# Attention in a two-layer step kernel: the copies of turned probabilities shared between ScalarE and VectorE

### What is the reference?

```python
def fox_prompt(q, k, v, logf):
    b, s = q.shape[:2]
    nb = s // Q_BLOCK                      # 1024 // 128 = 8 blocks of queries
    f_cum = jnp.cumsum(logf, axis=1).transpose(0, 2, 1)
    ...
    def block(args):
        i, q_i, f_i = args
        sc = jnp.einsum('bqhd,bkhd->bhqk', q_i, k).astype(jnp.float32) * scale
        sc = sc + (f_i[..., :, None] - f_cum[..., None, :])
        q_pos = i * Q_BLOCK + jnp.arange(Q_BLOCK)
        sc = jnp.where(k_pos[None, :] <= q_pos[:, None], sc, -jnp.inf)
        p = jax.nn.softmax(sc, axis=-1).astype(v.dtype)
        return jnp.einsum('bhqk,bkhd->bqhd', p, v)
    ...
```

### Which lines change?

Before, ScalarE copied every round of both heads, one after the other, and one counter `pt_sbuf` told TensorE of all of them. After, ScalarE copies the rounds of the pair's first head (e = 0) and VectorE those of the second (e = 1), each with a counter of its own. VectorE copies round 0 of step k-1 behind the first head's row maximum of step k, and round 1 behind the second head's. TensorE waits for the counter of the head whose tile it turns into, and for both ahead of the products with the values.

```diff
-        pt_sbuf = sem("pt_sbuf")
+        pt_sbuf = [sem(f"pt_sbuf{e}") for e in range(2)]
...
-                        wait(pe, pt_sbuf, n - 1)
+                        wait(pe, pt_sbuf[e], n // 2)
...
                     if q % 4 == 0:
-                        pe.wait_ge(pt_sbuf, ROUNDS[k] - 2 * (qb // 4 - q // 4))
+                        for e in range(2):
+                            pe.wait_ge(pt_sbuf[e], ROUNDS[k] // 2 - (qb // 4 - q // 4))
...
             def turned(k):                                   # ScalarE
                 qb = BLOCKS[k % NB]
                 for r in range(qb // 4 + 1):
                     w = min(4, qb + 1 - 4 * r) * P
-                    for e in range(2):
-                        n = rounds[0]
-                        act.wait_ge(pt_psum, n + 1)
-                        wait(act, o_done, k)
-                        A(PTS[e][:, r * 512:r * 512 + w], G[e][:, 2, 0:w], ACT.Copy).then_inc(pt_sbuf, 1)
-                        rounds[0] = n + 1
+                    act.wait_ge(pt_psum, ROUNDS[k] - 2 * (qb // 4 - r) - 1)
+                    wait(act, o_done, k)
+                    A(PTS[0][:, r * 512:r * 512 + w], G[0][:, 2, 0:w], ACT.Copy).then_inc(pt_sbuf[0], 1)
...
+            def turned(k, r):                                # VectorE
+                qb = BLOCKS[k % NB]
+                if r <= qb // 4:
+                    w = min(4, qb + 1 - 4 * r) * P
+                    dve.wait_ge(pt_psum, ROUNDS[k] - 2 * (qb // 4 - r))
+                    wait(dve, o_done, k)
+                    nc.vector.tensor_copy(PTS[1][:, r * 512:r * 512 + w], G[1][:, 2, 0:w]).then_inc(pt_sbuf[1], 1)
...
                     TS(FMX[:, 1, i:i + 1], FMX[:, 0, i:i + 1], -1.0, None, ALU.mult).then_inc(sc_ready, 1)
+                    if k:
+                        turned(k - 1, e)
...
+            for r in range(2):
+                turned(STEPS - 1, r)
             result(STEPS - 2)
```

More of the change, by code:

```diff
@@ L1491, in _ @@
             values_turned(NW - 1, 0)
-            rounds = [0]
             act.wait_ge(w_lo, U_OE + SLOTS)
```

### What did one profiled run look like?

One profiled execution on the slowest core, in us unless ns is written; L12 is line 12 of the kernel. 1 busy time (PEld: TensorE's weight loads), 2 busy tenths in 40 slices (PEclk: granted clock), 3 DMA queues, 4 the chain that ended last, 5 costly groups with the idle time before them and its releaser, 6 DMA issues.

```text
span 2725.3 us, 41420 instructions
## 1 busy us (share of the span) xinstructions
PE 2582.0 (95%) x16810; PEld 2464.0 (90%) x16810; DVE 1224.2 (45%) x1491; ACT 670.2 (25%) x942; POOL 886.0 (33%) x554
## 2 busy tenths in 40 slices
PE   5999977999999999999998999879999999999996
PEld 4999954559999999999997999779999999999996
DVE  5889975442533333333336200462533333333335
ACT  4311244441321111111123222221321111111121
POOL 2766631002333333333332221422333333333330
PEclk9999978999999999999999999889999999999998
DMA  3877878983111111111111212512111111111111
GB/s 141 300 270 255 298 278 299 325 290 109 39 47 47 46 46 46 46 46 46 46 52 31 105 47 71 175 51 101 32 55 46 46 46 46 46 46 46 46 42 62
DMA packets 123878, 287.10 MB, mean 105 GB/s; under 512 B 20181, under 2 KB 24150, under 8 KB 123258
## 3 DMA queue, kind: packets, MB, share of 16 engines
q1 hardware_dynamic: 86746, 170.86, 17.7%
q10 hardware_dynamic: 36736, 113.72, 13.7%
q0 software_dynamic: 288, 1.05, 0.1%
HBM read 263.38 MB, written 22.18 MB: 105 GB/s over the span
## 4 chain that ended last, share of the span: by engine, by line
PE 76%; DVE 11%; DMA 4%; issue 4%; SPq 2%; ACT 2%; POOL 1%; POOLq 0%; DVEq 0%; ACTq 0%
PE G L757 64%; DVE KTMP L1884 3%; PE G L809 2%; DMA XT<-in_ck 2%; DVE XT L1867 2%; SPq L639 2%; PE G L847 2%; PE G L1117 1%; PE M L970 1%; PE G L1011 1%; PE M L1062 1%; DVE QT L1828 1%; DMA HF<-in_cv 1%; PE G L1039 1%; DVE XT L1971 1%
## 5 line engine op out<-in xcount | busy, mean ns | idle before, releaser
L2354 POOL TENSOR_TENSOR WLO<-WRAW,WHI 128x1024 fp32r<-128x1024 f32 x192 | 464.6, 2425 | 1282.5 <-ACT WHI L1634 834.0
L757 PE MATMUL G<-HHI,WHI 128*128 128x344 f32 x3312 | 708.0, 322 | 12.7 <-DVE XT L1941 3.9
L757 PE MATMUL G<-HLO,WHI 128*128 128x344 f32 x3312 | 704.8, 321 | 0.0
L757 PE MATMUL G<-HHI,WLO 128*128 128x344 f32 x3312 | 701.6, 320 | 0.0
L757 PEld LDWEIGHTS G<-HHI,WHI 128*128 128x128 f32 x3312 | 558.7, 189 | 15.7 <-issue 12.3
L757 PEld LDWEIGHTS G<-HLO,WHI 128*128 128x128 f32 x3312 | 562.2, 189 | 0.0
L757 PEld LDWEIGHTS G<-HHI,WLO 128*128 128x128 f32 x3312 | 554.2, 189 | 0.0
L2101 DVE TENSOR_TENSOR XT<-XT,G 128x1032 f32<-128x1032 f32 x172 | 211.5, 1229 | 350.6 <-PE G L757 350.4
L1634 ACT ACTIVATE WHI<-WRAW 128x1024 fp32r<-128x1024 f32 x108 | 112.3, 1055 | 494.0 <-PE G L757 494.0
L757 PE MATMUL G<-HIDH,WHI 128*128 128x344 f32 x960 | 204.4, 321 | 0.0
L757 PE MATMUL G<-HIDL,WHI 128*128 128x344 f32 x960 | 202.9, 320 | 0.0
(11 more groups left out here) (332 smaller groups left out, 2773.5 us busy)
## 6 DMA issues: line engine op xcount, KB each, us to landing
WRAW<-in_w ACTq DMA_DIRECT2D x192, 512.0 KB, 3.6
XT<-in_ck SPq DMA_DIRECT2D x256, 256.0 KB, 4.6
HF<-in_cv SPq DMA_DIRECT2D x176, 256.0 KB, 4.6
XT<-in_cv SPq DMA_DIRECT2D x80, 256.0 KB, 4.6
XT<-in_xp SPq DMA_DIRECT2D x2, 4096.0 KB, 16.7
x_scr<-XT SPq DMA_DIRECT2D x1, 4128.0 KB, 12.2
XT<-x_scr SPq DMA_DIRECT2D x1, 4128.0 KB, 13.4
out_y<-XT SPq DMA_DIRECT2D x2, 1376.0 KB, 5.4
```

The source lines that it names most:

```text
L757: mm = pe.matmul(out[:, c], w, x[:, c * TC:(c + 1) * TC], start=first and n == 0, stop=last and n == 2)
L2354: TT(WLO[:, s], WRAW[:, s], WHI[:, s].bitcast(F32), ALU.subtract).then_inc(w_lo, 1)
```

### How long did it take before?

| | before |
|---|---|
| time, median of 3 runs | 2728.34 us (2727.93 to 2734.11) |
| the profiled execution: time, span | 2728.51 us, 2725.3 us |
| busy share of the span: PE, VectorE, ScalarE, GpSimd | 95%, 45%, 25%, 33% |
| attention stage (first and last copy of turned probabilities) | 368.2 to 609.6 us |
| in 360 to 612 us, busy: PE, VectorE, ScalarE | 218.9, 133.0, 112.9 us |

### What did the forecast say?

The prediction took TensorE's program order and VectorE's row maxima to bound the stage, ScalarE's copies little. 2.7 + 3 + 2 less 2 to 3 made about 5 us slower than 2728.3: 2733 us, range 2725 to 2741.

### Faster or slower?

Run time stayed within half a per cent, up by 0.50%.

| | before | after |
|---|---|---|
| time, median of 6 runs | 2728.89 us | 2744.40 us (2741.18 to 2751.89) |
| ratio, 95% interval | | 1.0050 (1.0039 to 1.0061) |
| the profiled execution: time, span | 2728.51, 2725.3 us | 2745.34, 2743.5 us |

The kernel became slower by 0.5%, some 14 to 16 us. The forecast of 2733 us had the direction and a third of the size; the time lies above its range, and the prediction gave a slowdown of more than 0.3% a chance of 0.25.

What follows compares the result with a forecast made beforehand.

Steps and rivals of the forecast that it cites:

- The bound of the stage: At 360 to 612 us, TensorE is mostly busy, in program order; its turns wait only 4.5 us for ScalarE's copies.
- Copies in parallel: Turning in the attention stage: 1 to 3 us back, mostly where ScalarE was busy with conversions; 2 to 3 in the total.
- The sum in VectorE's way: From 460.83 us VectorE's 3.94 us sample sum delays its copy, so TensorE's turns wait until about 466.6: 3 us once.
- The pair's first step: VectorE's copy between two 1.2 us row maxima delays scores and weighted sum: about 0.9 us at three boundaries, 2.7 us.
- Early steps and end of stage: Stage end and early steps, where VectorE also serves key pages: 1 to 3 us added, mostly hidden by transfers.

### Why was the prediction wrong on the size?

**What happened.** VectorE works in program order, and other engines wait for what stands in it: row maxima, results, sums over the keys' pages. The second head's copies lengthen that order by 27 us of work and by waits for TensorE's turns. The kernel before with work of equal length and with the same waits of VectorE put in the copies' places, work that nobody waits for, took 2740.55 us, 0.43% (0.30 to 0.56) over before, of the 0.50% (0.39 to 0.61) that the change cost. VectorE's longer order, without anyone waiting for the copies, is thus the main cause. On top, TensorE itself waits for the copies: the stretch behind VectorE's sum over the samples' probabilities (3.87 us) grew from 7.98 to 12.60 us in the trace; with the sum moved three steps later it took 7.97 us, and with the stand-in work, for which nobody waits, 8.15. In the trace this step is the largest single piece.

The loss reaches the time in two ways: TensorE is idle longer, and its matmuls take longer. The whole attention stage in one row (stretch, length, busy us of PE, PEld, DVE, ACT, POOL with instructions, granted clock of TensorE, DMA share, GB/s), before, after, and with the stand-in work:

```profile
362.62:614.02 251.40, 216.26 (x1947) 135.00 (x1945) 134.44 (x352) 113.83 (x245) 22.71 (x9) 0.93 0.84 298
```

```profile
365.54:628.91 263.37, 223.41 (x1946) 136.34 (x1944) 155.19 (x400) 94.60 (x197) 19.86 (x9) 0.88 0.82 287
```

```profile
364.06:623.62 259.56, 218.43 (x1946) 136.24 (x1944) 156.12 (x400) 113.76 (x245) 21.93 (x9) 0.91 0.82 291
```

With the change the stage grew by 12.0 us: TensorE's idle time (length less busy time) rose by 4.8 us, from 35.1 to 40.0, and the same matmuls took 7.2 us longer, at a granted clock of 0.88 instead of 0.93. With the stand-in work it grew by 8.2 us: 6.0 idle and 2.2 busy, at 0.91. With two counters in the kernel before and nothing else, idle time (35.5 us) and clock (0.93) stayed, and the busy time was 212.8 us, so it scatters by some 3.5 us; in all six traces with copies or stand-ins on VectorE it is 218.4 to 224.0 us, at a clock of 0.87 to 0.91. All the runs say the same: the mean granted clock of the whole execution was 0.969 in the six runs of the changed kernel, 0.971 in the five with the stand-in work, and 0.973 in the 21 of the kernel before that were measured beside the latter. Why the clock was lower was not tested.

**The step that failed: only waits were counted.** The prediction added up 2.7 us at the pairs' first steps, 3 us behind the sum and 2 us for early steps and end, less 2 to 3 us won back, about 5 us in all, and put the time of the matmuls themselves at nothing. TensorE's idle time in the stage rose by about that, 4.8 us. The 7.2 us by which the same matmuls became slower stand in no term of the sum. Among the terms, the gain came to nothing and the one behind the sum was too small; that the idle time met the sum all the same is in part luck.

**The bound of the stage: right.** The prediction said that TensorE's waits for ScalarE's copies were small. They were 4.5 us before and 4.4 after.

**Copies in parallel, 2 to 3 us back: wrong.** The prediction argued itself that the second head's first copy starts after its turn in either order, and then granted 1 to 3 us back, in its sum 2 to 3, for the places where ScalarE was busy. Nothing came back on balance: the turns' waits for ScalarE stayed, the weight loads' fell from 11.5 to 8.4 us, and 12.1 us ahead of turns and 7.8 us ahead of the products came as waits for VectorE. The Trainium skill advises, in "TensorEngine Tiling (Array Packing)", section "PSUM Bottleneck", to use both ScalarE and VectorE to empty PSUM where that copy may have become the bottleneck of a faster TensorE. Here it was not: ScalarE was waiting for turns for 86.5 us in the stage before, so its rate was not the limit, and sharing the copy cost 0.50%.

**The sum in VectorE's way, 3 us: right mechanism, too small.** It cost 4.6 us. The turn waited 2.73 us for the copy, as forecast; what the prediction lacked is that the sixteen value products behind the wait took 3.7 us instead of 2.1, at a granted clock of 0.86 over this stretch, 1.00 before.

**The pair's first step, 2.7 us: right mechanism, about right.** In the trace the stretch between the scores of a pair's first and second step grew by 1.16, 0.53 and 1.25 us, 2.9 in all; with the copy ahead of the first maximum it was 3.78 us again at the second and third boundary, as before. The slow clock that followed the third boundary took another 1.7 us (11.79 us for that step, 10.08 before), but a like loss shows without a longer wait there: the kernel before with two counters took 11.39 us.

**Early steps and end of stage, 1 to 3 us, mostly hidden by the transfers: the waits were hidden, the slower clock was left out.** The end alone cost 1.4 us, as the result of the last step but one stands behind the last copy in VectorE's order. The first eleven steps cost 2.8 us in the trace (1.2 of them at the first pair boundary), and with VectorE copying in the first ten steps only the kernel took 2736.58 us, 0.20% (0.10 to 0.29) over before. TensorE's longest waits in the first eleven steps (waiter, releaser, total us, times, longest; `M` are the value products, `in_cv` their pages), before:

```profile
PE M L970 <- DMA XT<-in_cv: 7.6, 2, 6.7
PE G L1011 <- DVE FMX L1971: 6.5, 4, 2.8
PE M L970 <- DMA HF<-in_cv: 4.6, 2, 3.4
```

After:

```profile
PE G L1039 <- DVE WRAW L1964: 8.3, 4, 4.0
PE M L970 <- DMA XT<-in_cv: 4.8, 2, 3.8
PE M L1063 <- DVE WRAW L1964: 4.0, 3, 1.9
PE G L1011 <- DVE FMX L1976: 3.5, 3, 2.7
```

The new waits for copies, 12.3 us, came in place of waits for pages (12.2 us before, 4.8 after) and for row maxima (6.5 and 3.5). TensorE's idle time there did not grow: 24.6 us before, 23.2 after, 25.4 with VectorE copying in these steps only. What grew is its busy time for the same matmuls: 73.9 us at a granted clock of 0.84 before, 78.2 us at 0.77 after. In the three traces without VectorE's copies in these steps it is 72.1 to 75.0 us, in the four with them 77.5 to 78.6, with the stand-in work 76.1. SyncE's queue, which issues the pages, did wait longer for TensorE to have used its values, 9.0 us against 4.7, and moved 269 GB/s against 279; but TensorE waited less for pages, so no loss by that shows. For VectorE's sums over the keys the queue waited no longer (30.9 us before, 30.1 after).

**What stays open.** VectorE's copies in the late steps alone cost 0.20% (0.09 to 0.31), of which the changed kernel's trace shows two pair boundaries and the end, 3.2 us together. 6.2 us of its longer span lie outside the attention stage. Ahead of the stage all these programs do the same work and yet begin it 0.8 to 3.7 us later than the kernel before; behind step 31 the experiments' traces took between 4 us less and 5 us more than before. So this part of a single trace is taken as scatter, not as an effect, and so is the split of the loss between load and late release finer than some 3 us: with the stand-in work the traced execution had a span 8.5 us longer than before, while the median over before was 11 us. That traced execution was the fastest of its five. Two things no run separates: the copies' work from VectorE's own waits for the turns ahead of them (26.8 and 10.6 us; 26.5 and 6.8 us with the stand-in work), and the lower granted clock from the order of the waits that came with it.

### What carries over to other kernels?

Before a copy is moved to an idler engine, read what waits for that engine next in its program order, not its busy share: VectorE was busy for half of the stage, and 27 us more of work in 252 us, with its waits, cost some 11 to 16. Sharing a copy can win no more than what the consumer waits for it: here 4.5 us ahead of turns, while the copying engine itself was waiting for 86.5 us. A stand-in, work of equal length with the same waits ahead of it that nobody waits for, separates what the load costs from what the dependence costs. And when a stage grows, its idle and its busy time are read apart: in the first eleven steps new waits took the place of old ones, and the loss stood in the same matmuls at a lower granted clock, where a sum of waits does not see it.

### What did the runs show of the hardware?

Over the eight traced executions the same 16,810 matmuls were busy for 2576.4 us at a mean granted clock of 0.975 and for 2594.2 us at 0.968. TensorE's granted clock did not follow the same wait the same way. At the third pair boundary TensorE stood for 1.62 us in the kernel before and 1.61 us in the kernel with two counters; behind it the sixteen turns took 2.61 us at a granted clock of 1.00 in the one, and 3.28 us at 0.69 in the other:

```profile
558.81:561.70 2.89, 2.85 (x24) 1.99 (x26) 1.91 (x9) 2.63 (x5) 0.00 (x0) 1.00 1.06 387
```

```profile
557.66:561.50 3.84, 3.80 (x24) 2.85 (x26) 2.14 (x10) 2.88 (x6) 0.00 (x0) 0.69 1.07 389
```

In the changed kernel, behind 1.88 us of waiting, the clock was 0.50, the lower of its two levels (1.2 GHz), from 570.00 to 574.90 us, and the turns took 3.83 us. So a step behind such a wait scatters by 1.3 us or more between kernels that do the same there, and a difference of that size in one trace is not yet an effect of the change.
